# One row pass, a GpSimd residual and a third accumulator pair in two mixers of a decoder trunk

### What is the reference?

```python
def rmsnorm(x, g):
    xf = x.astype(jnp.float32)
    y = xf * lax.rsqrt(jnp.mean(xf * xf, axis=-1, keepdims=True) + EPS)
    return (y * g.astype(jnp.float32)).astype(x.dtype)

    for i in range(DEPTH):
        g = norm_g[i]
        f = swiglu(rmsnorm(h, g[0]), ffn_w_in[i, 0], ffn_w_down[i, 0])
        h = h + FFN_HALF * rmsnorm(f, g[1])
        xm = rmsnorm(h, g[2])
        ...                                   # m = mixer(xm), ending in a 1024x1024 product
        h = h + rmsnorm(m, g[3])
        f = swiglu(rmsnorm(h, g[4]), ffn_w_in[i, 1], ffn_w_down[i, 1])
        h = h + FFN_HALF * rmsnorm(f, g[5])
```

### What does the change do?

For the 128-token tiles of the mixers of layers 1 and 2, VectorE waits for the power and then does rows times power times gain in one instruction that writes the temporary and frees the banks; GpSimd adds the temporary to h. The sample tile keeps its own steps. In these row stages rows take three pairs of banks (0 to 5), and the rest takes banks 6 and 7.

```diff
-    SETS = {'all': range(0, 8), 'A': range(0, 4), 'B': range(4, 8)}
+    SETS = {'all': range(0, 8), 'A': range(0, 4), 'B': range(4, 8), 'A6': range(0, 6), 'B2': range(6, 8)}
...
         sq = ('sqp',) + r
         put('sqp', sq, rowdone[r], t, b, a, to_junk(sq))
         rstd(sq, ('powp',) + r, t.P, a, half)
+        if r[1] in (1, 2) and r[2] == 1:
+            yield 2.2
+            put('rmul', ('mul',) + r, ('powp',) + r, t, a, b, k, f, gp, gk())
+            drop(b, b + 1)
+            yield 1.2
+            ad = ('padd',) + r
+            put('padd', ad, r, t, k)
+            give('tmp', k, ad)
+            hkey[t.hs] = ad
+            yield 1.0
+            return
         put('mul', ('mul',) + r, sq, t, b, k, f, gp, gk())
         drop(b, b + 1)
         yield 3.2
...
     def row_pair(taus, ti, r):
         ev = (('sqp',) + r, ('mul',) + r)
-        p = pair('A', ev, ev)
+        cls = 'A6' if r[1] in (1, 2) and r[2] == 1 else 'A'
+        p = pair(cls, ev, ev)
         for j in range(ti):
             if p is not None:
                 break
             S.need(taus[j].idx)
-            p = pair('A', ev, ev)
+            p = pair(cls, ev, ev)
...
     def tok_rows(site, taus, src, ready, keys, nk, spawn, skew=0):
-        MODE.chain = 'B'
+        MODE.chain = 'B2' if site[1:] == (1, 1) else 'B'
...
@@ mixer_c, ahead of its rows
-        MODE.chain = 'B'
+        MODE.chain = 'B2'
         rows_at[0] = S.now
...
@@ vector_program
+                elif k == 'rmul':
+                    _, ev, pw, t, a, b, x_, f, gp, gk = st
+                    P = t.P
+                    for x in gk + f:
+                        e.wait_ge(*at(x))
+                    e.wait_ge(*at(pw))
+                    e.scalar_tensor_tensor(out=tmp[x_][0:P, :], in0=psp(b)[0:P, :], scalar=sc(P, a), in1=gtab(gp)[0:P, :], op0=ALU.mult, op1=ALU.mult).then_inc(*up(ev))
...
@@ gpsimd_program
+                elif k == 'padd':
+                    _, ev, r, t, x_ = st
+                    P = t.P
+                    e.wait_ge(*at(('mul',) + r))
+                    e.tensor_tensor(out=h[0:P, t.hs, :], in0=h[0:P, t.hs, :], in1=tmp[x_][0:P, :], op=ALU.add).then_inc(*up(ev))
```

### What did one profiled run look like?

The page is one execution under the profiler, slowest core; times in us unless marked ns, Lnnn a source line. Parts: engine busy times, 40 slices in busy tenths (PEclk is TensorE's granted clock), DMA queues, the critical chain, the costliest instruction groups (busy, mean ns, idle before and its releaser), DMA issues.

```text
span 4652.7 us, 83197 instructions; the slowest of 8 cores (4632.4 to 4652.7 us)
## 1 busy us (share of the span) xinstructions
PE 4538.8 (98%) x30402; PEld 2709.4 (58%) x30402; DVE 1663.7 (36%) x2577; ACT 1318.1 (28%) x2741; POOL 611.9 (13%) x1099
## 2 busy tenths in 40 slices
PE   8997999999999999999999979999999999999999
PEld 5554656556565565555656556565665655656564
DVE  3246232373222532225232353222723236232522
ACT  3234122232222432225121233222322225121521
POOL 2111111111010210101111011011111112010110
PEclk9998999999999999999999999999999999999999
DMA  9659627265262652523656377272653636435351
GB/s 177 103 98 155 111 54 147 49 117 99 54 118 55 114 98 55 103 55 67 109 134 115 66 135 128 54 127 51 123 98 57 123 57 128 86 63 114 58 102 42
DMA packets 294565, 441.87 MB, mean 95 GB/s; under 512 B 157647, under 2 KB 202895, under 8 KB 294158
## 3 DMA queue, kind: packets, MB, share of 16 engines
q0 software_dynamic: 87840, 319.79, 39.8%
q1 hardware_dynamic: 206334, 116.76, 11.6%
HBM read 705.68 MB, written 18.60 MB: 156 GB/s over the span
## 4 chain that ended last, share of the span: by engine, by line
PE 92%; DMA 2%; DVE 2%; issue 1%; SPq 1%; ACT 1%; POOL 0%; DVEq 0%; ACTq 0%; POOLq 0%
PE ps L1621 29%; PE ps L1603 27%; PE ps L1608 27%; PE ps L1704 4%; PE ps L1722 1%; PE ps L1712 1%; PE ps L1654 1%; SPq L2427 1%; PE ps L1659 1%; DMA big<-xg 1%; DMA xg<-big 1%; PE ps L1630 0%; PE ps L1671 0%; DMA big<-xp 0%; DVE big L1963 0%
## 5 line engine op out<-in xcount | busy, mean ns | idle before, releaser
L1621 PE MATMUL ps<-big 128*128 128x512 bf16 (+1 forms) x6800 | 1452.5, 381 | 17.1 <-DVE big L1963 13.4
L1603 PE MATMUL ps<-big 128*128 128x384 bf16 (+4 forms) x8544 | 1440.8, 312 | 8.4 <-ACT big L1840 5.0
L1608 PE MATMUL ps<-big 128*128 128x384 bf16 (+4 forms) x8544 | 1437.3, 311 | 3.3 <-issue 3.3
L1952 DVE TENSOR_TENSOR big<-ps,big 128x384 bf16<-128x384 f32 (+4 forms) x1068 | 555.2, 520 | 1857.2 <-PE ps L1608 1821.2
L1621 PEld LDWEIGHTS ps<-big 128*128 128x128 bf16 (+1 forms) x6800 | 644.9, 99 | 782.8 <-issue 39.6
L1603 PEld LDWEIGHTS ps<-big 128*128 128x128 bf16 x8544 | 830.7, 98 | 441.4 <-issue 14.6
L1608 PEld LDWEIGHTS ps<-big 128*128 128x128 bf16 x8544 | 831.7, 98 | 435.8 <-issue 5.7
L1808 ACT ACTIVATE big<-ps 128x384 f32<-128x384 f32 (+4 forms) x1068 | 491.2, 460 | 1898.5 <-PE ps L1603 1896.6
L2290 POOL DMA_DIRECT2D big<-wst x608 | 327.9, 545 | 2415.8 <-PE ps L1608 1910.3
L2294 POOL TENSOR_TENSOR big<-big 128x1 f32<-128x1 f32 x425 | 265.0, 624 | 1507.1 <-ACT big L1834 1397.4
L1963 DVE TENSOR_TENSOR big<-ps,big 128x1024 f32<-128x1024 f32 x192 | 234.7, 1223 | 514.4 <-ACT big L1814 507.6
(11 more groups left out here) (165 smaller groups left out, 1425.2 us busy)
## 6 DMA issues: line engine op xcount, KB each, us to landing
big<-wst POOLq DMA_DIRECT2D x608, 512.0 KB, 8.3
big<-gains SPq DMA_DIRECT2D x52, 512.0 KB, 6.0
big<-xg SPq DMA_DIRECT2D x48, 284.0 KB, 6.6
big<-xp SPq DMA_DIRECT2D x16, 512.0 KB, 6.0
yp<-big SPq DMA_DIRECT2D x16, 512.0 KB, 2.9
big<-xg SPq DMA_DIRECT2D x16, 283.0 KB, 8.3
xg<-big SPq DMA_DIRECT2D x32, 96.0 KB, 5.1
big<-xgs SPq DMA_DIRECT2D x12, 256.0 KB, 8.1
```

What stands on the lines that cost most here:

```text
L1603: m = e.matmul(psb(b)[:, 0:n], lhsT=gv[:, kc, jj * 128:(jj + 1) * 128], rhs=xn[:, kc, nt.sl], start=(kc == 0), stop=(kc == 7))
L1608: m = e.matmul(psb(b + 1)[:, 0:n], lhsT=uv[:, kc, jj * 128:(jj + 1) * 128], rhs=xn[:, kc, nt.sl], start=(kc == 0), stop=(kc == 7))
L1621: m = e.matmul(dst, lhsT=lhs[:, kc, cols], rhs=wv[:, k2, hf * 512:(hf + 1) * 512], start=(kc == 0), stop=(kc == nk - 1))
L1952: e.tensor_tensor(out=gb[:, j, nt.sl], in0=psb(b + 1)[:, 0:n], in1=sg[x_][:, 0:n], op=ALU.mult).then_inc(*up(('gb', u)))
```

### How fast was the old version?

| | before |
|---|---|
| median of 3 runs | 4660.74 us (4656.14 to 4661.35) |
| the profiled execution, own time | 4654.26 us |
| its span on the slowest core | 4652.7 us |
| granted TensorE clock, per core | 0.992 to 0.994 |
| TensorE matmuls busy | 4538.8 us, 98% |
| VectorE busy | 1663.7 us, 36% |
| ScalarE busy | 1318.1 us, 28% |
| GpSimd busy | 611.9 us, 13% |
| VectorE row times gain, L1963, 128x1024 | x192, mean 1223 ns |
| VectorE scale and add h, L1979 | x192, mean 1282 ns |
| VectorE second norm, L1992 | x176, mean 1282 ns |
| ScalarE squares of the rows, L1814 | x192, mean 1020 ns |
| GpSimd power, L2294, 128x1 | x425, mean 624 ns |
| chain that ended last | TensorE 92%, DMA 2%, VectorE 2% |

### What happened to the run time?

Slower: a run takes 0.85% more time than it did.

| | before | after |
|---|---|---|
| median | 4661.05 us | 4702.76 us |
| ratio, 95% interval | | 1.0085 (1.0058 to 1.0113) |
| span of the profiled execution, slowest core | 4652.7 us | 4699.6 us |
| granted TensorE clock, per core | 0.992 to 0.994 | 0.990 to 0.991 |
| TensorE busy | 4538.8 us | 4556.5 us |

A forecast was written before the change was run, and what follows sets the result against it. TensorE was taken to set the pace, waiting there only for accumulator pairs. 4660.7 us less 5 us of pair waits, plus 5 us for late transposes and gates, gave about 4661 us, range 4650 to 4676.

The forecast's parts named there:

- At most 6.9 us of pair waits can be won: Mixers of layers 1 and 2: TensorE's waits for accumulator pairs, 1.1, 2.9 and 2.9 us in three of four, 0.15%.
- the sum: Whole kernel: 4660.7 us less 5 us of pair waits, plus 5 us for late transposes and gates, about 4661 us.
- A third pair covers the longer hold of a pair: Row stages: the pass also waits for the power and holds its pair longer; a third pair covers that.
- VectorE is relieved by 1.2 us per row tile: VectorE's row passes: one of about 1.3 us replaces two of 1.22 and 1.28 us, about 1.2 us saved per tile.
- The GpSimd addition takes 1.1 to 2.5 us, the engine works 2.3 to 4.3 us per tile: GpSimd per row tile: the residual's addition and two powers of 0.62 to 0.91 us, against 3.45 us of matmuls.
- Small delays are hidden: Mixer tiles: the new row of h comes 1.5 to 3 us later; small delays cost nothing, drift over eight tiles does.
- the 5 us for transposes and gates that come late: Term added to the time: 5 us for transposes and gates that come late or find only two banks left.
- the warning that GpSimd may fall behind: GpSimd in the row stages: 2.3 to 4.3 us a tile against 3.45 us of matmuls, so it may fall behind.
- The way to slower: Mixers: addition 3 us or more, GpSimd drifts 1 us a tile, 4 to 5 us wait at each end; about 4675 us.
- The last tile can be 4.6 us late: End of a mixer: the last tile's norm ended at 3386.4, its transpose began at 3391.1, so 4.6 us of slack.

### Why was the prediction wrong?

The main cause of the measured outcome, 1.0085 (1.0058 to 1.0113): the residual's addition on GpSimd (2.35 us) stands in that engine's in-order queue ahead of the next tile's power, and the new one pass needs that power. So power, pass and addition form a loop from tile to tile, at 5.2 to 5.5 us against 3.45 us of matmuls. The rows then wait for their banks, and the last tiles reach the next input product late. With the addition alone moved back to VectorE the kernel took 4653.4 us against 4654.5 us (0.9999, 0.9988 to 1.0010); with VectorE adding and GpSimd doing an idle addition in the same place it was slow again (1.0121, 1.0098 to 1.0144). My estimate is that of the 1.8 to 2.1 us by which the loop is too long, 1.0 us comes from the order alone and 0.7 to 1.0 us from VectorE and GpSimd stretching each other.

Point by point:

- **At most 6.9 us of pair waits can be won.** Right as a bound, but the 5 us of it that the sum counted on weren't won: with the whole change these waits grew. With the third pair alone the row matmuls' waits of the four mixers for the row pass went, and 6.5 us in the rest of the span stayed; the time was 0.9974 (0.9929 to 1.0018) of before, which shows no sure gain.
- **A third pair covers the longer hold of a pair.** Wrong. With the whole change the rows waited 21.2 us for the pass. A lead of one tile covers a delay that happens once; against a loop that loses 2 us a tile it is used up after a few tiles. With the rest of the change and only two pairs the waits were 42.1 us and the time 1.0116 (1.0098 to 1.0133) of before.
- **VectorE is relieved by 1.2 us per row tile.** In the row passes, yes (39 us in 32 tiles). But second norms beside GpSimd's additions took up to 3.3 us, and VectorE's busy time didn't fall (1663.7 us before, 1663.8 after).
- **The GpSimd addition takes 1.1 to 2.5 us, the engine works 2.3 to 4.3 us per tile.** The size was right when it ran alone: 2.35 us, and with two powers of 0.55 us 3.45 us a tile, as long as the matmuls. Beside a second norm it was 3.26 us, or the power behind it 1.55, about 4.4 us a tile. The Trainium skill, GPSIMD Engine Reference, section "3. Performance versus the Vector engine", has GpSimd 1.96 times slower than VectorE in an f32 tensor_tensor add of 2048 elements. The traces agree for 1024: 2.35 us against 1.22 us for the same addition on VectorE, 1.92 times.
- **The step that failed: "Small delays are hidden", and the 5 us for transposes and gates that come late.** The prediction compared GpSimd's work per tile with the matmuls' 3.45 us, as if only its load counted, and set 5 us against it. What counted in this in-order queue was the path through it: power 0.55 us, pass 1.28, addition 2.35, and the next power can't start before. In place of 5 us of late transposes, less 5 us of pair waits, the four mixers lost 22 us and the input products behind them another 22. With the same work in another order (addition behind the next power, second norm's squares behind the squares of the tile after) the rows' waits for the pass fell to 2.1 us. The total stayed at 1.0072 (1.0052 to 1.0091), as the last tiles then came later still: 7 us were lost in the mixers and 26 in the products, with GpSimd busy without a gap, for 4.1 us a tile, in the stretch read. So the warning that GpSimd may fall behind was right by itself; the sum put no more than those 5 us on it.
- **The way to slower: an addition of 3 us or more, 1 us of drift a tile, 4 to 5 us lost per mixer, 4675 us.** Right in kind, too small and held too unlikely. The addition took 2.35 us alone and 3.26 us beside a second norm, the drift was about 2 us a tile, and each mixer lost 9 to 14 us with the product behind it (44 us in four). Two things were left out of it. First, TensorE's clock: around these waits the granted clock stood at 1.2 GHz for 27.3 us of the eight stages (no time before, in the median of the cores), which I estimate at 12 to 14 of the 44 us. Second, that VectorE and GpSimd stretch each other.
- **The last tile can be 4.6 us late.** The slack was there, but the drift over eight tiles ate it: the input products behind the mixers lost 2.3, 2.6, 8.0 and 9.3 us.

### What carries over to other kernels?

Before work is moved to an idle engine, write down what each in-order queue would hold ahead of the next tile's first step, and sum the loop from tile to tile. In this kernel a loop of 5.2 to 5.5 us against 3.45 us of matmuls cost 44 us, while GpSimd was busy for 15% of the span. Changing the order can break one loop and close another in a neighbour's queue: with the addition alone moved behind the next tile's power, ScalarE's queue closed a loop of 6.5 us a tile, and the time was 1.0153 (1.0127 to 1.0178) of before. A further pair of banks bought a fixed lead here and left the rate of the loop as it was.

### What did the runs show of the hardware?

- A GpSimd addition with two f32 inputs in SBUF and a VectorE pass with two SBUF inputs hardly run at once. The second norm took 3.29 us, not 1.28, when it started just behind a 2.35 us addition, and the addition took 3.26 us when it started just behind the norm; a 128x1 power that ran beside such a norm took 1.55 us in place of 0.55. This agrees with the Trainium skill, GPSIMD Engine Reference, section "8. Key points", which says that GpSimd shares its SBUF interfaces with VectorE and contends with instructions of two SBUF inputs.
- A VectorE pass that reads one input from PSUM and one from SBUF was not stretched: with the addition alone moved behind the next power, such a pass took 1.28 us from 3391.02 beside an addition of 2.35 us from 3390.89, and its mean over 32 tiles was 1.28 us in every run with a GpSimd addition.
- On one core TensorE had waited 1.7 and 2.1 us for row passes when its granted clock fell to the lower level for 3.4 us: 16 row matmuls then spanned 5.29 us instead of 3.61. In the eight stages 30 us of added waits came with 27.3 us at the lower clock, an estimated 12 to 14 us more, so a wait of the bottleneck cost some 1.4 to 1.5 times its own length.
